# Two weight units in one transfer of 2 MiB, from the first gated block on

## What was changed

From the first unit of the first gated block on, two consecutive units lie beside each other in DRAM and travel in one transfer of 2 MiB: 128 rows of 16 KB. They land in two neighbouring slots, seen as one tile `raw_pair`; nine fixed pairs of slots are used, 18 slots in all, and the pair that becomes free first is taken. SyncE waits until both slots are free. TensorE waits for the whole pair with its first unit and at the second unit waits for nothing. The last four units, before the last three, travel alone in two halves each. With 132 units, this makes 64 transfers of 2 MiB and 8 of 0.5 MiB.

```diff
-LATE = 3
+LATE = 4
...
+PAIRED = [(0, 1), (2, 3), (4, 5), (QUARTERS_AT, QUARTERS_AT + 2), (QUARTERS_AT + 4, VD_AT), (VD_AT + 1, QUARTERS_AT + 1),
+          (QUARTERS_AT + 3, QUARTERS_AT + 5), (REST_AT, REST_AT + 1), (REST_AT + 2, REST_AT + 3)]
+FIRST_PAIRED = UNIT_NO[("FA", 0), 0]
...
-    for u in range(UNITS):
+    for u in range(FIRST_PAIRED):
...
+    come = {slot: place for place, slot, until in free if until == HALVES}
+    for u in range(FIRST_PAIRED, UNITS, 2):
+        pair = min(PAIRED, key=lambda p: max(come[slot] for slot in p))
+        for i, slot in enumerate(pair):
+            of.append(slot)
+            before.append(held.get(slot))
+            held[slot] = u + i
+            come[slot] = DONE_AT[u + i]
...
+            elif u in PAIR:
+                if part % 2 == 0:
+                    engine.wait_ge(pair_landed[PAIR[u]], 16 * PAIR_USE[u])
...
-            for u in range(4, UNITS - LATE):
+            for u in range(4, FIRST_PAIRED):
                 unit(u)
+            for u in range(FIRST_PAIRED, UNITS - LATE, 2):
+                slot_free(u)
+                slot_free(u + 1)
+                sp.dma_start(raw_pair[PAIR[u]][:, :], stream_pairs[(u - FIRST_PAIRED) // 2]).then_inc(pair_landed[PAIR[u]], 16)
...
-                w = raw[SLOT[UNIT_NO[b, part // 2]]]
+                u = UNIT_NO[b, part // 2]
+                paired = FIRST_PAIRED <= u < UNITS - LATE
+                w, start = (raw_pair[PAIR[u]], (u - FIRST_PAIRED) % 2 * UNIT) if paired else (raw[SLOT[u]], 0)
...
-                        c = part % 2 * HALF + (2 * s + side) * wid
+                        c = start + part % 2 * HALF + (2 * s + side) * wid
```

More of the change, by code:

```diff
@@ L179 @@
 PLACE_OF = [name for name, (_place, _until, count) in PLACES.items() for _ in range(count)]
+QUARTERS_AT, REST_AT = BASE_SLOTS + PLACE_OF.index("quarter0"), BASE_SLOTS + PLACE_OF.index("after_nsa")
+VD_AT = BASE_SLOTS + PLACE_OF.index("after_vd")
+PAIRED = [(0, 1), (2, 3), (4, 5), (QUARTERS_AT, QUARTERS_AT + 2), (QUARTERS_AT + 4, VD_AT), (VD_AT + 1, QUARTERS_AT + 1),
+          (QUARTERS_AT + 3, QUARTERS_AT + 5), (REST_AT, REST_AT + 1), (REST_AT + 2, REST_AT + 3)]
+FIRST_PAIRED = UNIT_NO[("FA", 0), 0]
 FREE_AT = {}
@@ L205 @@
 READ_BY = {name: max([DONE_AT[u] for u in range(UNITS) if SLOT[u] == BASE_SLOTS + i] + [PLACES[name][0]]) for i, name in enumerate(PLACE_OF)}
+PAIR = {u: next(n for n, p in enumerate(PAIRED) if SLOT[u] in p) for u in range(FIRST_PAIRED, UNITS)}
+PAIR_USE = {u: [PAIR[v] for v in range(FIRST_PAIRED, u + 1) if (v - u) % 2 == 0].count(PAIR[u]) for u in PAIR}
 USE = [SLOT[:u].count(SLOT[u]) + 1 for u in range(UNITS)]
@@ L371, in bucket_onehot, with build @@
     return (np.arange(BUCKETS + 1)[:, None] == row[None, :]).astype(np.float32)
-def build(nc, x_turned, own_turned, own_pairs, stream, cols_in, consts, w_gate, w2_in, table, onehot, final_gain, out):
+def build(nc, x_turned, own_turned, own_pairs, stream, stream_pairs, stream_last, cols_in, consts, w_gate, w2_in, table, onehot, final_gain, out):
     PE_AT, ACT_AT, DVE_AT, STEPS = schedule()
@@ L497, in build @@
         places += [R_H + 24 * KB + 8 * KB * n for n in range(2)]
+        raw_pair = [at(f"raw_pair{n}", [P, 2 * UNIT], places[p[0]]) for n, p in enumerate(PAIRED)]
+        assert all(places[p[1]] == places[p[0]] + 8 * KB for p in PAIRED)
         raw = [at(f"raw{n}", [P, UNIT], place) for n, place in enumerate(places)]
@@ L513, in build @@
         w_landed = [sem(f"w_landed{n}") for n in range(SLOTS)]
+        pair_landed = [sem(f"pair_landed{n}") for n in range(len(PAIRED))]
         half_landed, late_landed = sem("half_landed"), [sem(f"late_landed{n}") for n in range(2 * LATE)]
@@ L635, in _ @@
                     c = part * HALF
-                    sp.dma_start(raw[SLOT[u]][:, c:c + HALF], stream[u][:, c:c + HALF])\
+                    sp.dma_start(raw[SLOT[u]][:, c:c + HALF], stream_last[u - UNITS + LATE][:, c:c + HALF])\
                         .then_inc(late_landed[2 * (u - UNITS + LATE) + part], 16)
@@ L1535 @@
     shared = {
-        "x_turned": turned_rows(x), "stream": np.stack([data[b][u] for b, u in ORDER]),
+        "x_turned": turned_rows(x), "stream": np.stack([data[b][u] for b, u in ORDER[:FIRST_PAIRED]]),
+        "stream_pairs": np.stack([np.concatenate([data[b][u], data[b][u + 1]], axis=1) for b, u in ORDER[FIRST_PAIRED:UNITS - LATE:2]]),
+        "stream_last": np.stack([data[b][u] for b, u in ORDER[UNITS - LATE:]]),
         "cols_in": np.concatenate(vectors).T, "consts": np.stack([eye, two], axis=1),
```

## The program it belongs to

```python
h = rms_norm(x, norm_mix_g)
proj = h @ w_in                       # 2048 x 9752
...                                   # two attentions: o_nsa, o_d; gates g_a, g_b
x = x + (g_a * (o_nsa @ w_up_nsa) + g_b * (o_d @ w_up_diff)) @ w_out
h = rms_norm(x, norm_ff_g)
a, b = split(h @ w_ff_in, 2)          # 2048 x 11264
x = x + (silu(a) * b) @ w_ff_out      # 5632 x 2048
out = rms_norm(x, norm_final_g)
```

## Baseline

| | before |
|---|---|
| median of 3 runs | 880.04 us (877.63, 880.04, 907.44) |
| profiled execution, its own time | 878.32 us |
| span of its slowest core | 876.5 us |
| spans of the eight cores | 867.8 to 876.5 us |
| TensorE busy | 711.6 us (81%) |
| hardware queue of the weights | 269.56 MB, 92.1% of the time of 16 DMA engines |
| DRAM read over the span | 272.98 MB, 312 GB/s |
| chain that ended last | PE 52%, DMA 46% |
| the same chain from 420 us on | DMA of the weights 86.8%, matmuls of L747 10.3% |

### Profiler output for the unedited kernel

The page is one execution under the profiler, slowest core; times in us unless marked ns, Lnnn a source line. Parts: engine busy times, 40 slices in busy tenths (PEclk is TensorE's granted clock), DMA queues, the critical chain, the costliest instruction groups (busy, mean ns, idle before and its releaser), DMA issues.

```text
span 876.5 us, 7775 instructions; the slowest of 8 cores (867.8 to 876.5 us)
## 1 busy us (share of the span) xinstructions
PE 711.6 (81%) x3398; PEld 348.9 (40%) x3398; DVE 133.8 (15%) x238; ACT 119.5 (14%) x199; POOL 8.4 (1%) x18
## 2 busy tenths in 40 slices
PE   7999999999999999999997666666656666565666
PEld 6785776655445655576332111111111122111111
DVE  3865112210112222411100000000000000000001
ACT  4732111101212332102101000000000000001000
POOL 1000000000000000000000000000000000000000
PEclk8999999999999999999999999999999999999998
DMA  8937999997999999999999999999999999999992
GB/s 280 330 126 251 316 297 336 293 299 234 321 342 338 289 322 338 341 333 323 322 338 341 334 333 338 334 334 338 337 332 338 338 338 338 338 342 333 342 329 80
DMA packets 39569, 274.07 MB, mean 313 GB/s; under 512 B 4643, under 2 KB 4643, under 8 KB 7408
## 3 DMA queue, kind: packets, MB, share of 16 engines
q1 hardware_dynamic: 38304, 269.56, 92.1%
q0 software_dynamic: 1232, 4.01, 2.0%
HBM read 272.98 MB, written 0.58 MB: 312 GB/s over the span
## 4 chain that ended last, share of the span: by engine, by line
PE 52%; DMA 46%; DVE 1%; issue 0%; ACT 0%; SPq 0%; DVEq 0%; ACTq 0%
DMA raw<-in_stream 45%; PE ob L747 17%; PE acc L698 15%; PE acc L895 5%; PE acc L790 4%; PE acc L804 2%; PE ob L777 2%; PE ob L762 2%; PE misc L948 1%; DMA x_t<-in_x_turned 1%; PE ob L882 1%; PE tw L919 1%; PE tw L934 0%; PE tw L859 0%; PE tw L907 0%
## 5 line engine op out<-in xcount | busy, mean ns | idle before, releaser
L747 PE MATMUL ob<-raw,h_t 128*64 128x512 f32 (+1 forms) x768 | 171.5, 572 | 101.6 <-DMA raw<-in_stream 101.6
L747 PEld LDWEIGHTS ob<-raw,h_t 128*64 128x64 f32 x768 | 49.0, 137 | 219.2 <-DMA raw<-in_stream 145.3
L747 PE MATMUL ob<-raw,f_t 128*64 128x512 f32 x352 | 85.5, 605 | 47.8 <-DMA raw<-in_stream 46.6
L747 PE MATMUL ob<-raw,x_own 128*64 128x512 f32 x384 | 87.2, 598 | 0.0
L747 PEld LDWEIGHTS ob<-raw,f_t 128*64 128x64 f32 x352 | 21.4, 136 | 110.7 <-DMA raw<-in_stream 83.1
L698 PE MATMUL acc<-h_hi,w_lo 128*128 128x512 f32 x128 | 51.8, 405 | 5.0 <-DVE h_lo L1207 5.0
L698 PE MATMUL acc<-h_lo,w_hi 128*128 128x512 f32 x128 | 50.6, 395 | 0.0
L698 PE MATMUL acc<-h_hi,w_hi 128*128 128x512 f32 x128 | 50.5, 395 | 0.0
L1429 DVE SCALAR_TENSOR_TENSOR tw_in<-ob,ff_rstd,silu 128x512 f32<-128x512 f32 (+1 forms) x6 | 4.2, 707 | 267.1 <-PE ob L747 267.1
L747 PEld LDWEIGHTS ob<-raw,x_own 128*64 128x64 f32 x384 | 25.6, 136 | 46.6 <-issue 46.4
L1200 DVE TENSOR_TENSOR w_lo<-raw,w_hi 128x1024 fp32r<-128x1024 f32 x24 | 28.7, 1219 | 54.3 <-ACT w_hi L987 54.1
(11 more groups left out here) (186 smaller groups left out, 585.4 us busy)
## 6 DMA issues: line engine op xcount, KB each, us to landing
raw<-in_stream SPq DMA_DIRECT2D x248, 1024.0 KB, 32.7
raw<-in_stream SPq DMA_DIRECT2D x8, 512.0 KB, 22.8
x_t<-in_x_turned SPq DMA_DIRECT2D x3, 1024.0 KB, 18.0
bias<-bias_d POOLq DMA_DIRECT2D x4, 512.0 KB, 12.6
x_t<-in_x_turned SPq DMA_DIRECT2D x2, 256.0 KB, 8.4
x_t<-in_x_turned SPq DMA_DIRECT2D x1, 512.0 KB, 10.0
x_own<-in_own_turned SPq DMA_DIRECT2D x1, 512.0 KB, 26.3
x<-in_own_pairs POOLq DMA_DIRECT2D x1, 512.0 KB, 10.2
```

The lines of the kernel that those rows point to most:

```text
L747: t = mm(bank[side * OWN:(side + 1) * OWN, 0:wid], left, w[:, c:c + wid], start=kt == 0, stop=kt == KT_OF.get(b[0], KT) - 1)
```

## Forecast, written ahead of the run

The prediction took the transfers to set the pace, with the DMA engines always busy. It summed 880.04 - 1.9 + 0.5 = 878.6 us, then went to 877 us for possibly better memory reads, with a range of 867 to 886 us.

## On the chip

Run time stayed within half a per cent, down by 0.37%.

| | before | after |
|---|---|---|
| median of 12 runs each | 877.68 us | 874.27 us |
| ratio after / before, 95% interval | | 0.9963 (0.9946 to 0.9980) |
| profiled execution, its own time | 878.32 us | 875.93 us |
| span of its slowest core | 876.5 us | 874.1 us |
| packets of the weights' queue | 38304 | 29232 |

The kernel is 0.37% faster: 877.68 x 0.0037 = 3.2 us (1.8 to 4.7 us by the interval). Runs disturbed on one half of the chip are in the medians of both kernels, but not in the ratio.

A forecast was written before the change was run, and what follows sets the result against it.

The forecast's parts named there:

- What bounds the kernel there: Mid-stream, 600 to 700 us: transfers set the pace, DMA engines always busy at 337 GB/s, TensorE busy 62.49 us.
- The packet term: Over 128 units of the weights' stream: half the packets save 0.015 us per MiB, 1.9 us, 4 us at most.
- The coarser waits: TensorE waiting for whole pairs costs about 0.5 us at the end; SyncE waiting for two free slots costs nothing.
- The share of the bandwidth: A unit lands in 2.46 us at the end, 3.11 us mid-stream: a shared-bandwidth limit that longer rows don't lift.
- the extra 1.6 us: In the weights' stream: longer rows may also read a little better from memory, taking 878.6 us to 877 us.
- The added-up terms: Whole kernel: 880.04 us less 1.9 us for packets plus 0.5 us for coarser waits, giving 878.6 us.
- The strongest way to the other side: Queue holding transfers, not bytes: up to 18 units under way, thin end of some 12 us grows by half or more, 888 us.

## Review

### Why the forecast of 877 us held, and which of its terms was too small

**The main cause.** The kernel became 0.37% faster because the weights' rows are twice as long: the same bytes travel in half the packets, and each packet costs its engine some 6 to 10 ns beside its bytes. With the pairs, slots and waits of the change kept and the rows alone cut back to 8 KB, the ratio to the kernel before went from 0.9975, which the change gave beside it, to 1.0005, and the rate in mid-stream from 342.9 to 339.3 GB/s. With rows of 2 KB it was 1.0355 at 316.1 GB/s. Two rows of 8 KB side by side in DRAM, 256 bytes apart, gave 1.0000, so it is the number of packets and not the distance of the reads.

**What bounds the kernel there.** The forecast read, from a DMA share of 1.00 and a TensorE busy for 62 us of 100, that only the transfers matter. This held, and more strictly than expected: TensorE's work in the same 100 us grew to 74 us and the kernel was still faster.

**The packet term was too small.** The forecast took the cost of packets from the end of the kernel, where a unit landed in 2.46 us and two halves in 2.49 us, and made of it 0.015 us per MiB saved, 1.9 us over 128 units, 4 us at the most. Between rows of 8 and of 16 KB, all else alike, the ratios give 0.0030 of 870 us = 2.6 us, with an uncertainty of about 1.7 us either way, in which the 1.9 us still lie. The mean of the cores' spans is sharper, 866.4 us with rows of 8 KB and 863.2 us with 16 KB: 3.2 us, with an uncertainty of about 0.7 us (an estimate from the spread of 12 and of 10 executions), or 0.025 us per MiB. The rates in mid-stream give 0.033 us per MiB, 4.2 us over 128 units, but from one execution each: in the two profiled executions the mean spans lie 3.7 us apart, and in those of before and after the change the same rates give only 3.105 - 3.088 = 0.017 us per MiB, 2.2 us. The difference of 0.03 us in the forecast's rows came from one landing each, too few for a term of this size, and from a stretch in which most DMA engines had run dry (DMA share 0.18 from 856 to 868.6 us).

**The coarser waits.** The forecast put 0.5 us on TensorE's waiting for whole pairs, and nothing on SyncE's waiting for two slots. With rows of 8 KB in pairs, all that the change has besides longer rows sums to nothing that can be measured: ratio 1.0005 (0.9992 to 1.0018), at most 1.6 us. The 0.5 us fit in there but are not shown.

**The share of the bandwidth.** The forecast read the 2.46 us per unit at the end, against 3.11 us in mid-stream, as a shared bandwidth that longer rows don't lift. In mid-stream a rate of 343 GB/s remains far under what 2.46 us would give (426 GB/s), so most of the gap is something else than packets; but longer rows did lift the rate of a core by 0.5% (337.8 to 339.6 GB/s, before and after) to 1.1% (339.3 to 342.9, rows of 8 and of 16 KB). That the rest is a shared bandwidth was not tested. The forecast added that longer rows may also read a little better from memory, and took 1.6 us for it. The run with two rows side by side speaks against that, for the distance of the reads made no difference: the extra 1.6 us stood on the wrong ground, and made up for the undersized term.

**The luck in the number.** The added-up terms gave 1.4 us less than before, the forecast with its 1.6 us 3.0 us less, and 3.2 us were measured. That the 3.0 came so near owes to the added 1.6 us. The 877 us are 2.7 us above the measured 874.27, nearly all of it from the start: the forecast began at 880.04 us, the median of three runs, and the median of twelve is 877.68.

**The strongest way to the other side.** The forecast named a deeper queue: up to 18 units under way, an end that thins out for longer, 888 us. The first half came true, 16.5 MiB were under way. The second did not: the end from the fall of the DMA share to the last release took 14.4 us, before 14.6 (the forecast had said some 12). And with a wait that held five pairs under way, the ratio was 0.9970, against 0.9975 with eight: depth in this range makes no measurable difference.

**What the forecast did not see.** TensorE's granted clock fell, in the 100 us from 600 on from 1.00 to 0.83, over the span from 0.99 to 0.93 in the mean of the cores. Before, TensorE worked 1.94 us on a unit and then waited 1.25 us for the next (112.8 us in 90 waits, 500 to 800 us). After, it works on a pair and then waits 1.8 us (78.5 us in 44 waits). Two pairs in the timeline of the changed kernel, and the windows of the first and of 3 us in the second:

```profile
644.16 4.43 PE L777 MATMUL ob<-raw_pair,h_t 128*64 128x512 f32 x16 [1.72 <-DMA raw_pair<-in_stream_pairs]
650.35 5.74 PE L777 MATMUL ob<-raw_pair,h_t 128*64 128x512 f32 x16 [1.75 <-DMA raw_pair<-in_stream_pairs]
```

```profile
644.16:648.59 4.43, 4.43 (x16) 1.19 (x16) 0.00 (x0) 0.00 (x0) 0.00 (x0) 0.81 0.98 333
651.30:654.30 3.00, 3.00 (x8) 0.71 (x6) 0.00 (x0) 0.00 (x0) 0.00 (x0) 0.50 1.02 339
```

In the second pair the clock is at 0.50, its level of 1.2 GHz, for 3 us, and eight matmuls take as long. The 0.81 of the pair before is neither of its two levels, 1.2 and 2.4 GHz, and no run isolates what sets it. A pair's matmuls mostly take 4.4 to 5.8 us, where they take 3.65 us at the clock of 1.00, of 6.18 us until the next pair lands. It cost nothing here: with rows of 8 KB in pairs the clock was as low (0.94 over the span) and the time that of the kernel before. The Trainium skill, page "TensorE: Matmul & The Clock Gate", section "HAM oscillation — how this bites in real kernels", says that TensorE's waits for DMA between its groups of matmuls can put it back to half rate. The trace agrees, with 0.50 in these 3 us.

### What to carry to other kernels

Where a stream keeps the DMA engines busy all of the time, count packets per MiB and engine: some 6 to 10 ns each here, so that going from 2 to 8 KB rows was worth 3.4% of this kernel and from 8 to 16 KB only 0.3%. Size such a term from a controlled pair of row lengths in mid-stream, not from single landings at the end, where most engines are done. Keep such transfers on all 128 partitions: in halves of 64 a pair took 9.67 us in place of 6.18. And check the slack of the engine that consumes them: with coarser landings TensorE's clock was lower, and that was free here, where TensorE had a third of its time to spare.

### What the runs showed of the hardware

**Half of the partitions, under two thirds of the rate.** With each pair cut into two transfers of 64 partitions the kernel took 1093 us in place of 869. In its profiled execution they ran at 217 to 218 GB/s on five of the eight cores, 224 on a sixth and 250 to 252 on two, against 343 with all 128 partitions at once, and a pair took 9.67 us in place of 6.18. The Trainium skill, page "SBUF — State Buffer", section "Door 1: The DMA port swizzle", says that the DMA bandwidth depends on how many of 16 memory ports the partitions reach; by its table, partitions 0 to 63 reach eight. With its peak of 436 GB/s for all 16, half would be an estimated 218 GB/s; the 217 measured on five cores agree with that. The cores at 250 and 252 are above it and not explained, nor is one that was done after 902 us in another execution of this kernel. Which port a packet used is not in the trace.

**The cost of a packet.** The Trainium skill, page "DMA: Bandwidth & Descriptors", section "Why small descriptors are slow (HBM only)", gives a fixed overhead of about 3 cycles per packet; at the 850 MHz that the page names this is an estimated 3.5 ns. Here all that a packet costs beside its bytes is 6 to 10 ns, for packets of 2 to 16 KB with all eight cores streaming, about two to three times the estimate, and the measurement decides. Even with packets of 8 KB it is a measurable share, some 0.8% of a MiB's time (0.025 of 3.09 us).
